# Output projection and MLP feature-major in three token groups, with both post norms per group

## The chip, the cores and the metric

The kernel is one program on the 8 cores of a Trainium2 chip. Each core works on half a sequence of a batch of four, 1024 tokens; no core waits for another. Every core has TensorE (PE: matmuls, with PEld its weight loads), VectorE (DVE), ScalarE (ACT), GpSimd (POOL) and SyncE (SP), and 16 DMA engines. Here POOL issues the weight loads, with a cast from float32 to bfloat16, and SP nearly all other transfers. The metric is the device time of the slowest core in microseconds.

## The reference

A decoder block: a mixing sub-layer (one input projection, a convolution module and sparse attention, two gated projections that are merged), the output projection, a norm and a residual add, then an MLP with a norm before and after. The change touches what begins with `merged @ w_out`:

```python
def rms_norm(x, g):
    xf = x.astype(jnp.float32)
    y = xf * lax.rsqrt(jnp.mean(xf * xf, axis=-1, keepdims=True) + NORM_EPS)
    return (y * g.astype(jnp.float32)).astype(x.dtype)
...
    merged = jax.nn.sigmoid(gate_a) * y_conv + jax.nn.sigmoid(gate_b) * y_attn
    x = x + rms_norm(merged @ w_out, norm_mix_post)
    h = rms_norm(x, norm_mlp_pre)
    h = jnp.square(jax.nn.relu(h @ w_up)) @ w_down
    return x + rms_norm(h, norm_mlp_post)
```

The model width is 4096 and the MLP width 16384. Each norm's mean runs over the 4096 features of one token, so all feature chunks of a token must be there before its norm is known.

## The kernel before

Instructions are written out engine by engine in program order. `K.op`, `K.group` and `K.dma` put the needed semaphore waits ahead of each (`Buf` objects hold who wrote and who reads), so each engine's order and each DMA queue's order is the order in the program. A weight block is 128 x 4096, 1 MB in bfloat16; `load_w` puts it into one of four `wslots` through POOL's queue. There are eight PSUM banks.

Phases A0, A1, B and D (input projection, convolution, attention, merge) stay as they are. `phase_DE` then makes `mergedT`, features on the partitions, in 32 chunks of 1024 tokens. From there:

- The output projection E is token-major (`tm_proj`): a block of `mergedT` (128 features x 128 tokens) is the stationary operand, 512 columns of weights move, and the eight banks hold eight token tiles. It runs over 8 column groups x 4 weight blocks. `evacE` copies a bank to `zst`, ScalarE sums its squares into `ssq`, and SP stores to `p_z`. A barrier ends it.
- `norm_T` with `pre` (from `make_pre`) takes the eight token tiles in turn: it loads x and z (2 MB each), scales, adds, stores the new x to `p_x1`, squares, norms, and transposes on TensorE into `hT`, features on the partitions. A barrier ends it.
- The MLP runs in four quarters (`qf`). The up projection (`proj_fm`, feature-major) has weights stationary and 512 tokens of `hT` moving, 32 chunks x 2 groups; `evacF` writes the squared relu to `actq`. The down projection is token-major again (`tm_proj`), and `evacG` adds the partial sum from `p_acc` and stores it back. A barrier ends it.
- The last norm takes the eight token tiles in turn, with loads of x and y (2 MB each) and a store of 2 MB to `out`, three buffers each.

In phase A1 one projection already runs feature-major with three groups of 352 tokens (`tg3`, line 362), and in phase A0 (line 362 with `uc`, and `own_norm`) feature-major norms with float32 sums over partitions on TensorE (`rstd_of`, lines 380 to 386) run beside weight loads.

Of the kernel before, what the change touches and what calls it, by code (L numbers as in the profile page):

```python
# [16 lines left out]
NT = 8  # L17
# [116 lines left out]
def build_nc():  # L134
# [8 lines left out]
    xo = din("xo", [T, D])  # L143
# [6 lines left out]
    w_out_t = din("w_out_t", [8, 4, 128, D])  # L150
    w_up_t = din("w_up_t", [128, 128, D])
    w_dn_t = din("w_dn_t", [4, 8, 4, 128, D])
    gains = din("gains", [4, D])
# [15 lines left out]
    out = nc.dram_tensor("out", [T, D], F32, kind="ExternalOutput").ap()  # L169
# [7 lines left out]
    p_z = dscr("p_z", [T, D])  # L177
    p_x1 = dscr("p_x1", [T, D])
    p_acc = dscr("p_acc", [T, D])
# [30 lines left out]
    def load_w(src):  # L210
        i = wctr[0] % 4
        wctr[0] += 1
        K.dma(pool, wslots[i][:], src, w=[wslotB[i]], max_dma_last_dim=8192)
        return wslots[i], wslotB[i]

    def norm_T(src, gB, gBb, dstT, dstB, ntiles, xt, xtB, ubs, ubBs, st, stB, pre=None):
        for i in range(ntiles):
            x_t, x_b = xt[i % 2], xtB[i % 2]
            K.dma(sp, x_t[:], src[i * 128:(i + 1) * 128, :], w=[x_b])
            if pre is not None:  # L220
                pre(i, x_t, x_b)
            s_t = st[:, (i % 2) * 4:(i % 2) * 4 + 4]
            s_b = stB[i % 2]
            ub, ubB = ubs[i % 2], ubBs[i % 2]
            K.op(act, lambda: nc.scalar.activation(out=ub[:], in_=x_t[:], func=AF.Square,
                                                   accum_out=s_t[:, 0:1]), r=[x_b], w=[ubB, s_b])
            K.op(act, lambda: nc.scalar.activation(out=s_t[:, 1:2], in_=s_t[:, 0:1], func=AF.Sqrt,
                                                   scale=1.0 / D, bias=epsn[:, 0:1]), r=[constB], w=[s_b])
            K.op(dve, lambda: nc.vector.reciprocal(out=s_t[:, 2:3], in_=s_t[:, 1:2]), w=[s_b])
            K.op(dve, lambda: nc.vector.scalar_tensor_tensor(out=ub[:], in0=x_t[:], scalar=s_t[:, 2:3],  # L230
                                                             op0=ALU.mult, in1=gB, op1=ALU.mult),
                 r=[x_b, s_b, gBb], w=[ubB])
            for g in range(4):
                bk = 4 + g
                pst = banks[bk][:].bitcast(BF16)
                fns = []
                for j in range(8):
                    kc = g * 8 + j
                    fns.append(lambda kc=kc, j=j, pst=pst: nc.tensor.transpose(
                        out=pst[:, j * 128:(j + 1) * 128], in_=ub[:, kc * 128:(kc + 1) * 128], identity=idb[:]))  # L240
                K.group(pe, fns, r=[ubB, constB], w=[bankB[bk]])
                dst = dstT[:, g * 8:(g + 1) * 8, i * 128:(i + 1) * 128]
                srcv = pst.rearrange("p (a b) -> p a b", a=8)
                dB_ = dstB[g] if isinstance(dstB, list) else dstB
                if g % 2 == 0:
                    K.op(dve, lambda: nc.vector.tensor_copy(out=dst, in_=srcv), r=[bankB[bk]], w=[dB_])
                else:
                    K.op(act, lambda: nc.scalar.copy(out=dst, in_=srcv), r=[bankB[bk]], w=[dB_])

    def proj_fm(wsrcs, rhsT, rhsB, nkc, tok_groups, evac, bank0=0, after_chunk=None):  # L250
        cnt = 0
        for ci, src in enumerate(wsrcs):
            if nkc == 32:
                wt, wb = load_w(src)
            else:
                i = wctr[0] % 4
                wctr[0] += 1
                K.dma(pool, wslots[i][:, 0:nkc * 128], src, w=[wslotB[i]], max_dma_last_dim=8192)
                wt, wb = wslots[i], wslotB[i]
            for gi, grp in enumerate(tok_groups):  # L260
                lo, n = grp[0], grp[1]
                rT, rB = (grp[2], grp[3]) if len(grp) == 4 else (rhsT, rhsB)
                bk = bank0 + (cnt % 4)
                cnt += 1
                fns = []
                for kc in range(nkc):
                    fns.append(lambda kc=kc, bk=bk, wt=wt, lo=lo, n=n, rT=rT: nc.tensor.matmul(  # L267
                        banks[bk][:, 0:n], wt[:, kc * 128:(kc + 1) * 128], rT[:, kc, lo:lo + n],
                        start=(kc == 0), stop=(kc == nkc - 1)))
                K.group(pe, fns, r=[wb] + (rB if isinstance(rB, list) else [rB]), w=[bankB[bk]])  # L270
                evac(ci, gi, banks[bk], bankB[bk], lo, n)
            if after_chunk is not None:
                after_chunk()
# [12 lines left out]
    ssq = nc.alloc_sbuf_tensor("ssq", [128, NT, 8], F32)  # L286
    ssqB = Buf("ssq")
# [744 lines left out]
    def tm_proj(wsrc_of, lhsT, lhsB, nkb, evac, pre_cg=None):  # L1032
        for cg in range(8):
            if pre_cg is not None:
                pre_cg(cg)
            for kb in range(nkb):
                wt, wb = load_w(wsrc_of(cg, kb))
                for tt in range(NT):
                    fns = [lambda k8=k8, tt=tt, wt=wt, kb=kb: nc.tensor.matmul(  # L1039
                        banks[tt][:, 0:512], lhsT[:, kb * 8 + k8, tt * 128:(tt + 1) * 128], wt[:, k8 * 512:(k8 + 1) * 512],  # L1040
                        start=(kb == 0 and k8 == 0), stop=(kb == nkb - 1 and k8 == 7)) for k8 in range(8)]
                    K.group(pe, fns, r=[wb, lhsB[kb] if isinstance(lhsB, list) else lhsB], w=[bankB[tt]])
            for tt in range(NT):
                evac(cg, tt, banks[tt], bankB[tt])

    def phase_DE():
        mergedT = Tile("mergedT", [128, KC, T], BF16, 0)
        mgB = mergedT.buf()
# [4 lines left out]
        for c in range(32):  # L1053
# [260 lines left out]
```

How the kernel before makes its waits and increments, by code:

```python
    def wait(self, t):  # L51
        if t is None:
            return
        s, v = t
        if s is self.sem and self.name == "pe":
            return
        if self.seen.get(id(s), 0) >= v:
            return
        self.eng.wait_ge(s.h, v)
        self.seen[id(s)] = v
# [30 lines left out]
    def op(self, q, fn, r=(), w=()):  # L91
        self._deps(q, r, w)
        inst = fn()
        q.sem.n += 1
        inst.then_inc(q.sem.h, 1)
        t = (q.sem, q.sem.n)
        self._commit(t, r, w)
        return t
# [1 line left out]
    def group(self, q, fns, r=(), w=()):  # L100
        self._deps(q, r, w)
        inst = None
        for fn in fns:
            inst = fn()
        q.sem.n += 1
        inst.then_inc(q.sem.h, 1)
        t = (q.sem, q.sem.n)
        self._commit(t, r, w)
        return t
# [1 line left out]
    def dma(self, q, out, in_, r=(), w=(), **kw):  # L111
        self._deps(q, r, w)
        ring = self.dsems[id(q)]
        i = self.dnext[id(q)]
        self.dnext[id(q)] = (i + 1) % len(ring)
        s = ring[i]
        if s.n:
            q.wait((s, s.n))
        inst = q.eng.dma_start(out=out, in_=in_, **kw)
        s.n += 16
        inst.then_inc(s.h, 16)
        t = (s, s.n)
        self._commit(t, r, w)
        return t
```

## Time and profile before

| | us |
|---|---|
| median of 3 runs (7764.49 to 7765.16) | 7764.86 |
| the profiled execution | 7782.41 |
| its span, on the slowest core (6) | 7780.7 |
| spans of the eight cores | 7725.5 to 7780.7 |
| TensorE busy with matmuls in the span | 7157.7 (92%) |
| VectorE, ScalarE busy | 2201.2 (28%), 958.8 (12%) |

The span is the time from the first to the last instruction of a core; the execution's own time is that of its slowest core with 1.7 us around it. A duration in the rows below comes from this one execution, on core 6 where nothing else is said. Matmuls overlap one another, so the mean of one is longer than their pace; the pace is a stretch divided by the matmuls in it. In the records of core 6 some 2 in 100 matmuls are missing, in those of core 2 none in the stretches shown. Between the phases the end of one phase and the start of the next are read from the timeline.

### The profile page before, as it was taken

Reading aid. Unit: us, or ns where it says so; the run is one execution under the profiler, and the core shown is the slowest. Engines: PE = TensorE matmul, PEld = TensorE weight load, DVE = VectorE, ACT = ScalarE, POOL = GpSimd, SP = SyncE. Lnnn points to the kernel's source line nnn. Section 1 sums busy time; section 2 is a strip of 40 time slices with the busy share of each in tenths; the row PEclk is TensorE's granted clock in tenths of the full one; section 3 lists DMA queues with packets and bytes.
Section 4 is the critical chain, followed back from the end, with each engine's and each line's share of the span. In section 5 each row is a group of like instructions: output and inputs, shape, how many; then the busy total and the mean of one; then the engine's idle time right before and its main releaser. Section 6 shows DMA issues by size and latency. Waiting matters only on the chain.

```text
span 7780.7 us, 94173 instructions; the slowest of 8 cores (7725.5 to 7780.7 us)
## 1 busy us (share of the span) xinstructions
PE 7157.7 (92%) x35337; PEld 3427.2 (44%) x35978; DVE 2201.2 (28%) x3693; ACT 958.8 (12%) x1826; POOL 365.5 (5%) x547
## 2 busy tenths in 40 slices
PE   7799999899999999999639999999999999999991
PEld 2366544444454444444224444444444444444440
DVE  4468855334444412211241000100010000100004
ACT  2100000223333320001120000000000000000000
POOL 0000000000000000000000000000000000000000
PEclk9999999899999999999769999999999999999985
DMA  8944545543333345555564455544664456544658
GB/s 199 231 85 84 109 82 101 131 86 82 79 69 82 69 113 115 114 116 116 162 203 76 77 109 110 110 77 98 143 160 76 76 128 154 120 77 87 155 121 281
DMA packets 299358, 907.19 MB, mean 117 GB/s; under 512 B 27008, under 2 KB 67840, under 8 KB 292384
## 3 DMA queue, kind: packets, MB, share of 16 engines
q0 software_dynamic: 136048, 542.30, 39.1%
q1 hardware_dynamic: 162864, 358.84, 13.7%
q8 instruction: 294, 4.82, 0.3%
q14 instruction: 152, 1.25, 0.1%
HBM read 1243.01 MB, written 166.72 MB: 181 GB/s over the span
## 4 chain that ended last, share of the span: by engine, by line
PE 85%; DMA 6%; DVE 4%; issue 2%; ACT 1%; SPq 1%; DVEq 0%; ACTq 0%; POOL 0%; POOLq 0%
PE bank L1039 29%; PE bank L267 23%; PE bank L362 22%; PE bank L1070 6%; DMA xs_67<-xo_t 2%; PE bank L839 2%; PE bank L606 2%; PE bank L817 1%; DMA zf_71<-p_acc 1%; DMA p_kv<-sgb_70 1%; SPq L119 1%; DVE obf_12100 L878 1%; DMA out<-xf_68 0%; DVE zt L1108 0%; DMA xs_67<-xc_t 0%
## 5 line engine op out<-in xcount | busy, mean ns | idle before, releaser
L362 PE MATMUL bank<-uT_65,wslot 128*128 128x512 bf16 (+1 forms) x9643 | 1977.6, 363 | 47.3 <-DVE uT_65 L467 26.3
L1039 PE MATMUL bank<-wslot,actq 128*128 128x512 bf16 x8028 | 1789.3, 383 | 9.1
L267 PE MATMUL bank<-hT,wslot 128*128 128x512 bf16 x8028 | 1761.5, 379 | 22.7 <-DMA wslot<-w_up_t 14.1
L362 PEld LDWEIGHTS bank<-uT_65,wslot 128*128 128x128 bf16 x9792 | 968.2, 99 | 982.1 <-issue 91.0
L1039 PEld LDWEIGHTS bank<-wslot,actq 128*128 128x128 bf16 x8192 | 808.5, 99 | 989.2 <-issue 97.0
L267 PEld LDWEIGHTS bank<-hT,wslot 128*128 128x128 bf16 x8192 | 801.9, 98 | 981.5 <-issue 16.1
L1153 DVE TENSOR_TENSOR actq<-rl 128x512 bf16<-128x512 f32 x256 | 177.1, 692 | 1610.3 <-ACT rl L1152 1610.3
L514 DVE SCALAR_TENSOR_TENSOR yb_2668<-glu_2667,cps,yb_2668 128x1024 f32<-128x1024 f32 x480 | 615.9, 1283 | 44.1 <-DVE yb_2668 L514 0.9
L1152 ACT ACTIVATE rl<-bank 128x512 f32<-128x512 f32 x256 | 152.8, 597 | 2956.6 <-PE bank L267 2956.6
L1164 DVE TENSOR_TENSOR ost<-bank,part 128x512 f32<-128x512 f32 x192 | 131.5, 691 | 1222.3 <-PE bank L1039 1133.8
L1039 PE MATMUL bank<-wslot,mergedT_29074 128*128 128x512 bf16 x2007 | 440.0, 379 | 3.9 <-DVE mergedT_29074 L1079 1.7
L820 ACT ACTIVATE emt_12097<-bank 128x512 bf16<-128x512 f32 (+1 forms) x736 | 343.4, 519 | 371.8 <-PE bank L817 253.9
L1039 PEld LDWEIGHTS bank<-wslot,mergedT_29074 128*128 128x128 bf16 x2048 | 200.3, 98 | 243.6 <-issue 2.2
L119 POOL DMA_DIRECT2D wslot<-w_in_t x170 | 117.5, 696 | 2690.3 <-PE bank L362 1361.1
L362 PE MATMUL bank<-uc_66,wslot 128*128 128x512 bf16 x1066 | 234.5, 379 | 2.0 <-DMA wslot<-w_in_t 0.8
L1070 PE MATMUL bank<-convT_28413,wslot 128*128 128x512 bf16 x1004 | 230.1, 379 | 1.1
L1070 PE MATMUL bank<-attnT_28414,wslot 128*128 128x512 bf16 x1003 | 229.9, 379 | 1.1
L831 DVE TENSOR_TENSOR emt_12097<-emt_12097,msk_12090 128x512 bf16<-128x512 bf16 x448 | 171.7, 394 | 198.0 <-ACT emt_12097 L820 187.4
L839 PE MATMUL bank<-Rs_12096,emt_12097 128*128 128x129 bf16 x1600 | 160.2, 221 | 15.3 <-DVE obf_12100 L878 8.2
L1018 DVE TENSOR_SCALAR sgb_12089<-sgt_12088 128x512 bf16<-128x512 f32 x128 | 61.9, 484 | 384.8 <-ACT sgt_12088 L1017 340.1
L119 POOL DMA_DIRECT2D wslot<-w_dn_t x128 | 89.9, 702 | 1695.9 <-PE bank L1039 1442.8
L119 POOL DMA_DIRECT2D wslot<-w_up_t x128 | 89.9, 703 | 1651.5 <-PE bank L267 1436.6
(180 smaller groups left out, 2974.2 us busy)
## 6 DMA issues: line engine op xcount, KB each, us to landing
wslot<-w_in_t POOLq DMA_DIRECT2D x158, 1024.0 KB, 8.6
wslot<-w_up_t POOLq DMA_DIRECT2D x128, 1024.0 KB, 8.1
wslot<-w_dn_t POOLq DMA_DIRECT2D x128, 1024.0 KB, 8.8
p_acc<-ost SPq DMA_DIRECT2D x256, 256.0 KB, 5.4
part<-p_acc SPq DMA_DIRECT2D x192, 256.0 KB, 10.3
xs_67<-xo_t SPq DMA_DIRECT2D x64, 528.0 KB, 10.6
wslot<-w_out_t POOLq DMA_DIRECT2D x32, 1024.0 KB, 8.7
xs_67<-xc_t SPq DMA_DIRECT2D x32, 512.0 KB, 5.5
```

What stands on the lines that cost most here:

```text
L119: inst = q.eng.dma_start(out=out, in_=in_, **kw)
L267: fns.append(lambda kc=kc, bk=bk, wt=wt, lo=lo, n=n, rT=rT: nc.tensor.matmul(banks[bk][:, 0:n], wt[:, kc * 128:(kc + 1) * 128], rT[:, kc, ...
L362: fns = [lambda kc=kc, bk=bk: nc.tensor.matmul(bk[:, 0:n], wt[:, kc * 128:(kc + 1) * 128], rhs[:, kc, lo:lo + n], start=(kc == 0), stop=(k ...
L514: K.op(dve, lambda: nc.vector.scalar_tensor_tensor(out=y_, in0=u_[:, 2 + j:2 + j + T], scalar=cps[:, c, j:j + 1], in1=y_, op0=ALU.mult, op ...
L606: fns.append(lambda l=l, rhs=rhs: nc.tensor.matmul(bk[:, 0:127], w1[:, l * 256 + hc * 128:l * 256 + hc * 128 + 128], rhs, start=(l == 0), ...
L820: K.op(act, lambda: nc.scalar.activation(out=e[:, lo:hi], in_=bk[:, lo:hi], func=AF.Exp, scale=SCALE), r=[bb], w=[eB])
L831: K.op(dve, lambda: nc.vector.tensor_tensor(out=e[:, lo:hi], in0=e[:, lo:hi], in1=msk[:, j.jt, lo:hi], op=ALU.mult), r=[mskB[j.jt]], w=[eB])
L839: fns = [lambda qt=qt: nc.tensor.matmul(OB[qt // 2][:, (qt % 2) * OC:(qt % 2) * OC + j.ncol], e[:, qt * 128:(qt + 1) * 128], j.R, start=(q ...
L1039: fns = [lambda k8=k8, tt=tt, wt=wt, kb=kb: nc.tensor.matmul(banks[tt][:, 0:512], lhsT[:, kb * 8 + k8, tt * 128:(tt + 1) * 128], wt[:, k8 ...
L1070: fns = [lambda kc=kc: nc.tensor.matmul(bk[:, 0:512], wt[:, kc * 128:(kc + 1) * 128], rhs[:, kc, sl], start=(kc == 0), stop=(kc == 15)) fo ...
L1152: K.op(act, lambda: nc.scalar.activation(out=rl[:, i, :], in_=bank[:, 0:512], func=AF.Relu), r=[bb], w=[rlB[i]])
L1153: K.op(dve, lambda: nc.vector.tensor_tensor(out=actq[:, ci, lo:lo + n], in0=rl[:, i, :], in1=rl[:, i, :], op=ALU.mult), r=[rlB[i]], w=[aqB ...
```

## The change

Everything from the output projection to the end becomes feature-major: the weight block is stationary, tokens move, and the result has features on the partitions. `xo`, `gains`, `p_z`, `p_x1`, `out` and the weights' layouts on the host follow; x comes from `xo_t`, the gains from `gv`. No transposes are left. The 1024 tokens form three groups `G3` of 352, 336 and 336, and `dense3` makes one chunk of 128 output features for one group.

In E, and in the last quarter's down projection, the chunks come in the order of `staggered`: chunk i for all groups, then chunk 16 + i for group 0 alone, i from 0 to 15; then chunks 16 to 27 for groups 1 and 2, with their weights loaded a second time; then chunks 28 to 31 for group 1, then for group 2. So group 0 is complete after 32 entries. The first eight chunks of the up projection run group by group, with four of their weight blocks in extra tiles `wx`; all others run chunk by chunk over the three groups.

`prep(gi)` is a generator with the norm after E for one group, the residual add, and the MLP's input (written over `merged` in place, without its norm factor, which `evacF` applies). `final(gi)` is the last norm of one group. Both go over 32 feature chunks, and each needs a float32 sum over partitions on TensorE first (`rstd_part`). They stand in a list `bg`; `tick(k)` puts their next k steps into the program after a `dense3`. A generator is worked off before the next one begins. Squares are summed at each evacuation (`square_into`).

The diff, cut to its core; removed are `norm_T`, `proj_fm`, `tm_proj`, `make_pre`, `phase_F` and the second half of `phase_DE`, shown above:

```diff
+    def dense3(wt, wb, rhs, gi, c, evac, rB, mid=None):
+        lo, n = G3[gi]
+        bk, bb = next_bank()
+        step = KC // len(rB)
+        for i, bs in enumerate(rB):
+            fns = [lambda kc=kc: nc.tensor.matmul(bk[:, 0:n], wt[:, kc * 128:(kc + 1) * 128], rhs[:, kc, lo:lo + n],
+                                                  start=(kc == 0), stop=(kc == KC - 1)) for kc in range(i * step, (i + 1) * step)]
+            t = K.group(pe, fns, r=[wb] + bs, w=[bb])
+        if mid is not None:
+            mid()
+        evac(c, gi, bk, bb, lo, n)
+        return t
+
+    def staggered():
+        sched = []
+        for i in range(16):
+            sched += [(i, [0, 1, 2]), (16 + i, [0])]
+        return sched + [(c, [1, 2]) for c in range(16, 28)]
...
+    def rstd_part(acc, accB, sl, n):
+        bk, bb = next_bank()
+        K.op(pe, lambda: nc.tensor.matmul(bk[:, 0:n], onesf[:], acc[:, sl], start=True, stop=True), r=[accB, ccB], w=[bb])
+        K.op(act, lambda: nc.scalar.activation(out=acc[:, sl], in_=bk[:, 0:n], func=AF.Sqrt, scale=1.0 / D,
+                                               bias=epsn[:, 0:1]), r=[bb, constB], w=[accB])
+        K.op(dve, lambda: nc.vector.reciprocal(out=acc[:, sl], in_=acc[:, sl]), w=[accB])
...
+        def evacE(c, gi, bk, bb, lo, n):
...
+            K.op(dve, lambda: nc.vector.tensor_copy(out=dst, in_=bk[:, 0:n]), r=[bb], w=[dB])
+            if gi > 0:
+                K.dma(sp, p_z[c, :, sl], dst, r=[dB], w=[pzB[c][gi]])
+            square_into(acc1, acc1B[gi], dst, dB, sl, n, nacc1[gi] == 0)
...
+        def prep(gi, tE):
...
+            if gi == 0:
+                xr, xrB, zr, zrB, nr, ahead = xs, xsB, None, None, 5, 3
+            else:
+                (xr, zr, xrB, zrB), nr, ahead = big, 8, 6
...
+            for _ in range(ahead):
+                load_x()
+                load_z()
+            held = []
+            for _ in range(4):
+                yield
+            rstd_part(acc1, acc1B[gi], sl, n)
+            yield
+            for kc in range(KC):
+                if kc + ahead < KC:
+                    load_x()
+                    load_z()
...
+                K.op(dve, lambda: nc.vector.scalar_tensor_tensor(out=z_, in0=z_, scalar=gv[:, 1, kc:kc + 1], in1=acc1[:, sl],
+                                                                 op0=ALU.mult, op1=ALU.mult), r=[acc1B[gi], constB], w=[zB])
+                K.op(dve, lambda: nc.vector.tensor_tensor(out=x_, in0=x_, in1=z_, op=ALU.add), r=[zB], w=[xB])
+                while held:
+                    held.pop()()
+                square_into(acc2, acc2B[gi], x_, xB, sl, n, kc == 0, held)
+                K.op(act, lambda: nc.scalar.activation(out=mh[:, kc, sl], in_=x_, func=AF.Identity, scale=gv[:, 2, kc:kc + 1]),
+                     r=[xB, constB], w=[hb])
+                K.dma(sp, p_x1[kc, :, sl], x_, r=[xB], w=[px1B[kc][gi]])
+                yield
...
+        sched = staggered()
+        for i, (c, gs) in enumerate(sched):
+            wt, wb = load_w(w_out_t[c])
+            for gi in gs:
+                t = dense3(wt, wb, mh, gi, c, evacE, [[mgB]])
+                tick(2)
+            if i == 31:
+                bg.append(prep(0, t))
+        ws = [load_w(w_out_t[c]) for c in range(28, 32)]
+        upw = [load_w(w_up_t[c], (wx[c].t, wxB[c])) for c in range(4)]
+        for gi in (1, 2):
+            for c in range(28, 32):
+                t = dense3(*ws[c - 28], mh, gi, c, evacE, [[mgB]])
+                tick(3)
+            bg.append(prep(gi, t))
...
+        for gi in range(3):
+            if gi == 2:
+                drain()
+            for c in range(8):
+                if gi == 1 and c == 0:
+                    while len(bg) > 1:
+                        tick(1)
+                lo, n = G3[gi]
+                mid = (lambda: rstd_part(acc2, acc2B[gi], slice(lo, lo + n), n)) if c == 0 else None
+                dense3(*upw[c], mh, gi, c, evacF, [[b] for b in hB[gi]], mid)
+                tick(3)
...
+            def final(gi):
...
+                for _ in range(6):
+                    load_x1()
+                for _ in range(4 if gi else 6):
+                    load_y()
+                yield
+                yield
+                yield
+                rstd_part(acc3, acc3B[gi], sl, n)
+                yield
+                for c in range(KC):
+                    if c + 6 < KC:
+                        load_x1()
+                    while len(yq) < min(KC, c + 13):
+                        load_y()
+                    (x_, xB), (y_, yB) = xq[c], yq[c]
+                    K.op(dve, lambda: nc.vector.scalar_tensor_tensor(out=y_, in0=y_, scalar=gv[:, 3, c:c + 1], in1=acc3[:, sl],
+                                                                     op0=ALU.mult, op1=ALU.mult), r=[acc3B[gi], constB], w=[yB])
+                    K.op(dve, lambda: nc.vector.tensor_tensor(out=x_, in0=x_, in1=y_, op=ALU.add), r=[yB], w=[xB])
+                    K.dma(sp, out[c, :, sl], x_, r=[xB])
+                    yield
...
+            if last:
+                ws = [load_w(w_dn_t[qf, c]) for c in range(28, 32)]
+                for gi in (1, 2):
+                    for c in range(28, 32):
+                        dense3(*ws[c - 28], actq[0], gi, c, evacG, aq8)
+                        tick(3)
+                    bg.append(final(gi))
+                drain()
```

In `final`, x and the output share eight buffers `xf`, and y has sixteen. For group 0, z and y stay in SBUF (`zg`, `yg`); for the others they go through `p_z` and `p_y3`.

## Rows read from the trace of the kernel before

**Rows 1.** The page's slices: busy tenths of PE and DVE, granted clock in tenths.
```profile
PE   7799999899999999999639999999999999999991
...
DVE  4468855334444412211241000100010000100004
...
PEclk9999999899999999999769999999999999999985
```

**Rows 2.** The page's chain that ended last, share of the span by engine.
```profile
PE 85%; DMA 6%; DVE 4%; issue 2%; ACT 1%; SPq 1%; DVEq 0%; ACTq 0%; POOL 0%; POOLq 0%
```

**Rows 3.** Timeline of PE around the first norm: start us, us, instructions.
```profile
3779.83 26.50 PE L1039 MATMUL bank<-wslot,mergedT_29074 128*128 128x512 bf16 x120
...
4040.87 34.31 PE L267 MATMUL bank<-hT,wslot 128*128 128x512 bf16 x148 [14.07 <-DMA wslot<-w_up_t]
```

**Rows 4.** Timeline of the last norm: start us, us, engine, line.
```profile
7599.61 8.58 PE L1039 MATMUL bank<-wslot,actq 128*128 128x512 bf16 x32
...
7635.63 4.49 DVE L1108 SCALAR_TENSOR_TENSOR zf_70<-zf_70,stf,gF 128x4096 f32<-128x4096 f32 x1 [21.34 <-DMA zf_70<-p_acc]
7640.29 4.42 DVE L1110 TENSOR_TENSOR xf_67<-xf_67,zf_70 128x4096 f32<-128x4096 f32 x1 [0.17 <-DVE zf_70 L1108]
...
7768.24 0.53 POOL L119 DMA_DIRECT2D out<-xf_68  x1 [12.65 <-DVE xf_68 L1110]
```

**Rows 5.** PE windows, core 5, then core 7: us, busy (count), clock, DMA.
```profile
7450.00:7500.00 50.00, 50.00 (x233) 1.00 0.64 150
...
7350.00:7400.00 50.00, 50.00 (x233) 1.00 0.69 150
7450.00:7500.00 50.00, 50.00 (x192) 0.81 0.62 146
```

**Rows 6.** Windows of PE, core 2: us, busy (matmuls), clock, DMA share, GB/s.
```profile
450.00:850.00 400.00, 400.00 (x2683) 1.00 0.45 83
4100.00:4400.00 300.00, 300.00 (x1391) 1.00 0.43 76
```

**Rows 7.** Timeline of PE in phase A0, 250 to 405 us.
```profile
254.23 3.86 PE L380 MATMUL bank<-acco_69,onesf 128*128 128x352 f32 x6 [31.52 <-DVE acco_69 L411]
...
369.68 7.07 PE L362 MATMUL bank<-uc_66,wslot 128*128 128x512 bf16 x32 [0.75 <-DMA wslot<-w_in_t]
```

**Rows 8.** Instructions by line: xcount | busy us, mean ns | idle before.
```profile
L514 DVE SCALAR_TENSOR_TENSOR yb_2668<-glu_2667,cps,yb_2668 128x1024 f32<-128x1024 f32 x480 | 615.9, 1283 | 44.1 <-DVE yb_2668 L514 0.9
...
L664 DVE TENSOR_TENSOR glu_2667<-bank,sgs_2671 128x352 f32<-128x352 f32 x48 | 25.2, 524 | 78.5 <-ACT sgs_2671 L662 78.5
...
L1108 DVE SCALAR_TENSOR_TENSOR zf_70<-zf_70,stf,gF 128x4096 f32<-128x4096 f32 x3 | 13.5, 4485 | 38.1 <-DMA zf_70<-p_acc 38.1
...
L386 DVE RECIPROCAL acco_69<-acco_69 128x352 f32<-128x352 f32 x3 | 6.8, 2314 | 1.3 <-ACT acco_69 L384 1.3
...
L384 ACT ACTIVATE acco_69<-bank,epsn 128x352 f32<-128x352 f32 x3 | 1.7, 554 | 4.4 <-PE bank L380 4.4
```

**Rows 9.** Tile p_acc: issue ns min/median/max on SP; landing of its transfers.
```profile
L119 SPq DMA_DIRECT2D p_acc<-ost x256: 319/320/327, 4528.4 to 7609.4; - x128
...
DMA to landing us min/median/max: 2.0/7.7/54.4
```

**Rows 10.** DMA of the whole span: one queue's share; issues, KB, median landing us.
```profile
q0 software_dynamic: 136048, 542.30, 39.1%
...
p_acc<-ost SPq DMA_DIRECT2D x256, 256.0 KB, 5.4
...
p_q<-sgb_2672 SPq DMA_DIRECT2D x32, 128.0 KB, 2.2
```

**Rows 11.** DMA of the stretch 300 to 403 us, phase A0.
```profile
q1 hardware_dynamic: 4175, 11.58, 35.2%
...
xs_67<-xo_t SPq DMA_DIRECT2D x17, 528.0 KB, 21.0
```

**Rows 12.** Window of the last norm: busy of five engines, clock, DMA share, GB/s.
```profile
7600.00:7781.00 181.00, 8.19 (x32) 3.15 (x29) 76.70 (x37) 5.97 (x18) 4.29 (x8) 0.52 0.87 298
```

More of the change, by code:

```diff
@@ L1 @@
-from contextlib import ExitStack
 import numpy as np
@@ L149, in build_nc @@
     w_ao_t = din("w_ao_t", [32, 128, 16 * 128])
[L150 removed]
+    w_out_t = din("w_out_t", [32, 128, D])
     w_up_t = din("w_up_t", [128, 128, D])
[L152 to L153 removed]
+    w_dn_t = din("w_dn_t", [4, 32, 128, D])
     convp = din("convp", [128, 16, 34])
@@ L168, in build_nc @@
     identf = din("identf", [128, 128])
-    out = nc.dram_tensor("out", [T, D], F32, kind="ExternalOutput").ap()
+    out = nc.dram_tensor("out", [KC, 128, T], F32, kind="ExternalOutput").ap()
     p_q = dscr("p_q", [16, 128, T], BF16)
@@ L176, in build_nc @@
     p_conv = dscr("p_conv", [16, 128, T], BF16)
-    p_z = dscr("p_z", [T, D])
-    p_x1 = dscr("p_x1", [T, D])
-    p_acc = dscr("p_acc", [T, D])
+    p_z = dscr("p_z", [KC, 128, T])
+    p_x1 = dscr("p_x1", [KC, 128, T])
+    p_y3 = dscr("p_y3", [KC, 128, T])
     p_y = dscr("p_y", [16, 128, T])
@@ L208, in build_nc @@
     K.dma(sp, idf[:], identf[:, :], w=[constB])
[L210 to L273, printed above, removed]
@@ L275, in build_nc, with load_w @@
+    def load_w(src, slot=None):
+        if slot is None:
+            i = wctr[0] % 4
+            wctr[0] += 1
+            slot = (wslots[i], wslotB[i])
+        K.dma(pool, slot[0][:], src, w=[slot[1]], max_dma_last_dim=8192)
+        return slot
     epsn = nc.alloc_sbuf_tensor("epsn", [128, 2], F32)
@@ L1030, in build_nc, with phase_D @@
     dt = phase_B()
[L1032 to L1048, printed above, removed]
+    G3 = [(0, 352), (352, 336), (688, 336)]
+    XA = KC * T * 2
+    ZG = KC * G3[0][1] * 4
+    WX = XA + ZG
+    RS2 = WX + 4 * 8192
+    MLP0 = XA + KC * T * 2
+    goff_ = gatesT_off - base
+    def dense3(wt, wb, rhs, gi, c, evac, rB, mid=None):
[15 more added lines that the diff above has]
+        return sched + [(c, [1, 2]) for c in range(16, 28)]
+    def phase_D():
+        merged = Tile("merged", [128, KC, T], BF16, 0)
+        mgB = merged.buf()
         convT, attnT, gat, tmp = dt["convT"], dt["attnT"], dt["gat"], dt["tmp"]
@@ L1195, in build_nc @@
+    merged, mgB = phase_D()
+    phase_EF(merged, mgB)
     K.barrier()
@@ L1303, in make_in_maps, with unpack @@
     return maps
+def unpack(out):
+    return np.asarray(out, np.float32).reshape(D, T).T
 def kernel(**inputs):
@@ L1311 @@
         b, h = c // 2, c % 2
-        outp[b, h * T:(h + 1) * T] = np.asarray(res.results[c]["out"], np.float32)
+        outp[b, h * T:(h + 1) * T] = np.asarray(res.results[c]["out"], np.float32).reshape(D, T).T
     return outp
```

326 lines of the change are left out of this document (202 added, 124 removed).

## The prediction

> **What bounds the kernel now.** I read the slices first. TensorE is nine tenths busy almost everywhere and its clock is granted in full; in the half that the change touches there are two holes, halfway (the digits 6 and 3) and at the very end [rows 1]. The chain by line agrees: 85% of the span is TensorE [rows 2]. So there are two ways to gain, fewer matmul microseconds or smaller holes. The timeline gives the holes their size. The last matmul of the output projection ends at 3779.83 + 26.50 = 3806.3 and the first of the up projection starts at 4040.9 [rows 3]: 234.5 us, in which `norm_T` with its `pre` goes through eight token tiles one after the other. The last matmul ends at 7599.61 + 8.58 = 7608.2 and the span at 7780.7 [rows 4]: 172.5 us for the last norm. Together 407.0 us is what a change of these norms can give back at most; the matmuls between run back to back.
>
> Core 7, and core 6, the slowest, like it (the 8 in its last clock digits [rows 1]), ended at a granted clock of 0.81 while core 5 of the same die had 1.00 [rows 5], so the profiled execution (7782.4 us) is longer than the median of the runs (7764.9). I work the change out on the profile and take it from the median.
>
> **Matmuls get narrower.** Before, each pair of weight block and K step is 512 moving columns, twice for 1024 tokens. After, `dense3` makes three of 352, 336 and 336. A core with complete records shows 400 us / 2683 = 149.1 ns for 352 columns and 300 / 1391 = 215.7 ns for 512 [rows 6]; the line through both gives 0.416 ns a column and 142.4 ns for 336. Three cost 433.9 ns and two cost 431.4. There are 32 x (32 + 128 + 128) = 9216 such sets, so +23 us. I cost token-major against feature-major at nothing else on TensorE: weight loads lie beside either width, or the two paces would not differ by the columns alone.
>
> Nine `rstd_part` (three norms, three groups) are new on TensorE. Three such fp32 sums took 3.86 us in phase A0 [rows 7]: 1.3 each, 12 us for nine; some fall into waits, so +8. The evacuations, one or two VectorE operations of some 0.5 us and one of ScalarE in a group of 4.56 us, I cost at nothing: VectorE is at 0 to 2 tenths between the holes [rows 1], and eight PSUM banks buffer what comes late.
>
> **The loop that sets the norms.** `prep` and `final` walk over 32 feature chunks; this loop decides the change. On VectorE a chunk of `prep` is one scaled multiply and two adds of 336 columns. From the rows of the same forms [rows 8], 1283 ns at 1024 and 4485 at 4096 columns make 566 at 336, and 524 at 352 makes 508: 1.58 us. Between dependent ones lie 0.17 (7635.63 + 4.49 to 7640.29 [rows 4]), which makes 1.75, and with an evacuation of 0.53 for every three chunks 1.93. On the SP queue a chunk issues a load of x, one of z and a store. With eight buffers and loads six ahead, the load waits until the store of two chunks earlier has landed. Two chunks thus take one landing and three issues of 0.32 to 0.42 us [rows 9], some 1.2 us: step = (landing + 1.2) / 2. The landing of a 172 KB store does not stand in the trace. The nearest rows are 256 KB stores: at least 2.0 us [rows 9], median 5.4, the latter next to weight loads [rows 10]. During `prep` of groups 1 and 2 and in the tail hardly a weight is loaded, but two loads lie in the queue ahead of each store, so I take 3.0, near the low end: a step of 2.1 us. The bounds are 1.6 (landing 2.0; VectorE's 1.93 holds in `prep`) and 3.3 (landing 5.4).
>
> The Trainium skill, page "DMA: Bandwidth & Descriptors", section "Anatomy of one DMA — SWDGE (gpsimd) path", counts 2.0 us fixed and bytes over 436 GB/s for each DMA, and its section "Bandwidth" advises at least 1 MiB a DMA, which speaks against 172 KB pieces. By that price (an estimate, and for the other queue) a store lands in 2.4 us, the step is 1.8 and the sum below would be -199 us, 7566. The 5.4 us median disagrees with it.
>
> **Group 0 of the first norm** has cover: after `sched` item 31, 24 groups of 4.56 us (32 x 142.4 ns) and eight more follow, 146 us, and `prep(0)` needs 32 x 2.1 = 67. What it costs is DMA. In 24 groups, 109 us, there are 12 weight loads; a load of 1 MB takes 39.1% x 7780.7 / 517 = 5.9 us of all sixteen engines (the queue's 542.3 MB are 517 such loads [rows 10]), 71 us. Also 4.1 MB of z and 11.5 MB of x loads and stores, at 11.58 MB in 35.2% of 103 us [rows 11] 49 us: 120 wanted, 109 there. The last down projection has the same order with partial sums in and out, 71 + 62. But in that stretch of A0 the engines were full and TensorE waited 0.75 us for weights [rows 7], and the eight banks hold 36 us of groups. Between 0 and 40 us for both, I take +18. The re-read of 16 weight chunks in each staggered order is in these loads.
>
> **Groups 1 and 2 are not covered.** `prep(1)` begins when E's group 1 ends. TensorE reaches its sum after two groups of group 2 (9.1 us); with 1.3 for it, 0.55 for the root and 2.3 for the reciprocal [rows 7, 8] the first chunk starts at 13.3 and the last ends at 13.3 + 67.2 = 80.5. TensorE's other work is 18.2 (group 2), 38.2 (up, group 0, eight chunks at 4.77), two sums and seven eighths of group 1's first chunk (4.0; it waits in eighths): 63.0. It waits 17.5. `prep(2)` starts only when `prep(1)` has ended, its sum stands after group 1's second chunk (10.6 us with root and reciprocal), and its chunks end at 77.8; group 1's remaining work with four microseconds of group 2 is 39.1: a wait of 38.7. Behind these waits on TensorE stands all the rest of the up projection. After a wait this long the clock starts low: before, the first 148 recorded up matmuls took 34.31 us [rows 3], and 215.7 ns each would make 32.6 (2 in 100 records are missing); 2 us each time. Together +60 in place of 234.5.
>
> **The new tail.** After the last matmul 24 chunks of group 1 are left, since the last four groups have 12 ticks, four of them before the first chunk, and all 32 of group 2: 56 x 2.1 = 118. The switch between them (loads, sum, root, reciprocal) costs 7, the last evacuation 2, the last store and the end 8 (12.5 after a 2 MB store [rows 4]): 135 in place of 172.5. VectorE alone would need 566 + 508 + 170 ns a chunk, 70; the bytes, 149 pieces of 172 KB, 86 us at the 298 GB/s of the old tail [rows 12], so neither sets it at this step.
>
> **The sum**: -407 + 23 + 8 + 18 + 60 + 135 = -163 us, 7619 for the profiled execution and 7764.9 - 163 = 7602 for the runs. A microsecond more of step costs 32 + 32 + 56 = 120 us.
>
> **Rivals.**
> *The norms are shorter.* Stores land in 2.0 us with little else queued: `prep` is held by VectorE at 1.93 (-11), the tail at 1.6 (-28), and the queues suffice (-18): -220, 7545. For it: `p_q`, a smaller store, landed in 2.2 at the median [rows 10]. Against: two loads precede each store.
> *The other side: the store's landing holds the loop.* At 5.4 us the step is 3.3, the sum -163 + 144 = -19, 7746; with the full 40 of DMA, 7768. It turns slower from a step of 2.1 + 163/120 = 3.5, a landing of 5.7. For it: that is the median with weights in flight [rows 10], and in A0 with full queues landings reached 21 [rows 11]. Against: no weights are loaded during these loops.
> *The clock.* Core 7 went from 233 matmuls in 50 us to 192 at 0.81 with the same work [rows 5], 21% more, at neither of the two levels of 1.2 and 2.4 GHz, and core 6 likewise. After the change there are 4.0 ms of matmuls here, with smaller rests; from 776 us of them at 0.81 on, the gain is gone; all of it would be 8440. Against: core 6 was dense from 4041 to 7400 us with its clock digits at 9 throughout [rows 1].
> The Trainium skill, page "TensorE: Matmul & The Clock Gate", section "Part 1: The HAM clock gate", says that three cores of a die in dense matmuls bring the whole die to 13/16 of 2.4 GHz. The trace disagrees: core 5 of that die kept 1.00 beside core 7's 0.81 [rows 5].
>
> **How the numbers follow.** Forecast, steps of 1.9 to 2.6 (7560 to 7665): 0.50. Shorter norms, 7500 to 7560: 0.27. A slow loop, from 7665 up: 0.16, of it 0.09 still faster, 0.03 same, 0.04 slower. Clock: 0.05, slower. The last 0.02 is open. Some 0.2% (15 us) is what a measurement tells from no change. Faster 0.87, same 0.04, slower 0.09. The range 7530 to 7720 leaves a tenth below (it cuts the shorter-norm case) and a tenth above.
>
> **What would show it.** Right: matmuls of 149 and 142 ns; two TensorE waits in the first eight up chunks of about 18 and 39 us, on `prep`'s products; SP waiting for stores of `p_x1` and `out`; the last matmul some 135 us before the end. Wrong: a step other than 2.1 us between stores of the tail, landings above 5, TensorE waiting for `wslot` in the staggered halves, or a granted clock of 0.81 for long.

## The result and the profile after

The changed kernel takes 7688.6 to 7700.6 us (runs in which one die's cores show a lower granted clock are left out here and below), against 7764.86 before: a ratio of 0.9906, 95% interval 0.9887 to 0.9926. It is faster, as forecast, but by under 1%: some 73 us by the ratio, where 163 were forecast. The profiled execution took 7688.8 us; its slowest core is core 3 with a span of 7687.1.

The slices of the page after:

```profile
PE   7789999999999999999859999999999999999992
...
DVE  4468855424444422322361111111111111111234
...
PEclk9999999899999999999979999999999999999996
DMA  8944544533333355567974455445764467544898
```

The hole halfway is an 8 and a 5 in place of 6 and 3 [rows 1]; the last slice is still nearly empty. The DMA line is at 9 in the slice of the 8, at 7 in that of the 5, and at 8, 9 and 8 in the last three.

The windows of core 3 show the stretches apart (us; busy us and count of PE, PEld, DVE, ACT and POOL; clock; DMA share; GB/s):

```profile
3368.00:3681.00 313.00, 312.57 (x2145) 210.06 (x2146) 66.92 (x130) 32.31 (x66) 23.15 (x33) 1.00 0.71 135
3681.00:3866.00 185.00, 145.83 (x931) 94.50 (x930) 77.34 (x153) 45.24 (x95) 12.65 (x18) 0.91 0.94 191
3866.00:4045.00 179.00, 103.86 (x650) 65.35 (x649) 111.75 (x217) 71.46 (x153) 0.71 (x1) 0.76 0.72 197
...
4397.00:7064.00 2667.00, 2667.00 (x18431) 1803.20 (x18429) 295.64 (x576) 140.26 (x288) 134.79 (x192) 1.00 0.54 108
7064.00:7372.00 308.00, 308.00 (x2116) 206.79 (x2114) 66.09 (x128) 32.30 (x66) 23.18 (x33) 1.00 0.81 165
7372.00:7540.00 168.00, 146.41 (x967) 96.42 (x964) 67.19 (x130) 15.35 (x32) 8.43 (x12) 0.94 0.97 223
7540.00:7687.00 147.00, 1.46 (x2) 0.50 (x2) 64.93 (x128) 1.02 (x2) 0.00 (x0) 0.52 0.78 209
```

From the top: the output projection until group 0 is complete, no loss; the rest of it beside `prep(0)`, 39 us without a matmul, DMA engines 0.94 busy; the first up chunks beside `prep(1)` and `prep(2)`, 75 us without one; 2.7 ms without a gap; the last down projection, dense until group 0 is complete; the rest of it beside `final(0)`, 22 us lost, DMA 0.97; and the tail.

What TensorE of core 3 waited for from 3300 us to the end (total us, times, longest):

```profile
PE bank L978 <- ACT merged_29074 L1140: 75.1, 10, 9.5
PE bank L978 <- DVE zsE_32227 L1081: 36.1, 11, 14.0
PE bank L978 <- DVE ost_39243 L1264: 21.3, 6, 6.5
PE bank L1031 <- DVE acc_55_32225 L1064: 9.0, 2, 5.9
```

L1140 is `prep`'s product, L1081 and L1264 are the evacuations of the output and of the last down projection (their banks were not free), L1064 is the sum of squares ahead of `rstd_part`.

The cores differ in these rows. In the output projection the wait for `zsE` and the wait for the sum in `acc` behind it trade places: 36.1 and 3.1 us on core 3, 21.2 and 28.8 on core 1. Together they are 34.6 to 50.0 us on the eight cores, 43.7 in the mean. So where the waits of two kernels are compared below, means over the eight cores stand beside the rows of the slowest core; after the change they are 70.8 us for `prep`'s products and 23.0 for `ost`.

Line by line on the timeline of core 3: the output projection runs from 3368.4 to 3866.2, 497.8 us where 1024 sets of 433.9 ns make 444.3; the first up quarter takes 530.6 to 4396.8, 86.3 above its matmuls; the next 2667.5 are 1.6 above; the last down projection ends at 7539.9, 31.2 above; the tail is 147.2. On the same core, start of the output projection to end of span went from 7758.1 - 3369.1 = 4389.0 to 4318.7: -70.3 us.

| term of the sum | forecast | measured |
|---|---|---|
| holes removed | -407 | -407 [rows 3, 4] |
| narrower matmuls | +23 | +23 + 1.6 |
| nine sums on TensorE | +8 | in the next three rows |
| staggered halves | +18 | +53.5 + 31.2 |
| first up chunks | +60 | +86.3 |
| tail | +135 | +147.2 |
| sum | -163 | -64 |

(The holes are those of core 6 before, so the sum misses core 3's -70 by 6.)

### The profile page after: what moved, and what is told of

Its sections match the earlier page's. It is cut to its first block, busy times and chain, and to the rows that moved or that the text cites. A ratio compares the mean times of both kernels' runs of the same rounds, so it can differ in the third digit from the quotient of the medians.

```text
span 7687.1 us, 117491 instructions; the slowest of 8 cores (7661.5 to 7687.1 us)
## 1 busy us (share of the span) xinstructions
PE 7197.5 (94%) x44956; PEld 4305.4 (56%) x44956; DVE 2399.3 (31%) x4557; ACT 1035.1 (13%) x2035; POOL 379.4 (5%) x563
## 4 chain that ended last, share of the span: by engine, by line
PE 82%; DMA 10%; DVE 3%; issue 2%; SPq 1%; ACT 1%; DVEq 0%; ACTq 0%
PE bank L978 49%; PE bank L295 22%; PE bank L1016 6%; DMA xs_67<-xo_t 2%; DMA out<-xf_66611 2%; PE bank L772 2%; PE bank L539 2%; PE bank L750 1%; SPq L118 1%; DMA p_x<-xsE_32226 1%; DMA p_x<-xs_61_36933 1%; DMA p_kv<-sgb_70 1%; DVE obf_12100 L811 1%; DMA xsE_32226<-xo_t 1%; DMA xs_67<-xc_t 0%
## 5 line engine op out<-in xcount | busy, mean ns | idle before, releaser
L978 PE MATMUL bank<-merged_29074,wslot 128*128 128x336 bf16 (+1 forms) x14976 | 2180.9, 309 | 37.8 <-DVE zsE_32227 L1081 36.1
L978 PEld LDWEIGHTS bank<-merged_29074,wslot 128*128 128x128 bf16 x14976 | 1468.5, 98 | 749.8 <-issue 42.6
L978 PE MATMUL bank<-actq_37230,wslot 128*128 128x352 bf16 (+1 forms) x12288 | 1787.5, 309 | 21.5 <-DVE ost_39243 L1264 21.3
L978 PEld LDWEIGHTS bank<-actq_37230,wslot 128*128 128x128 bf16 x12288 | 1204.2, 98 | 604.2 <-issue 24.8
L295 PEld LDWEIGHTS bank<-uT_65,wslot 128*128 128x128 bf16 x9792 | 968.7, 99 | 985.2 <-issue 98.1
L1184 DVE SCALAR_TENSOR_TENSOR rlE_32229<-bank,acc_60_32230 128x336 f32<-128x336 f32 (+1 forms) x384 | 197.0, 513 | 1510.1 <-PE bank L978 1509.7
L1189 ACT ACTIVATE actq_37230<-rlE_32229 128x336 bf16<-128x336 f32 (+1 forms) x384 | 186.9, 487 | 2862.8 <-DVE rlE_32229 L1184 2862.6
L1264 DVE TENSOR_TENSOR ost_39243<-bank,part_39242 128x336 f32<-128x336 f32 (+1 forms) x256 | 130.9, 511 | 893.3 <-PE bank L978 891.4
L295 PEld LDWEIGHTS bank<-uc_66,wslot 128*128 128x128 bf16 x1088 | 106.3, 98 | 131.4 <-issue 4.0
L1261 DVE COPY ost_39243<-bank 128x336 f32<-128x336 f32 (+1 forms) x96 | 49.3, 513 | 395.3 <-PE bank L978 395.3
```

Source lines behind the costliest of these rows:

```text
L295: fns = [lambda kc=kc, bk=bk: nc.tensor.matmul(bk[:, 0:n], wt[:, kc * 128:(kc + 1) * 128], rhs[:, kc, lo:lo + n], start=(kc == 0), stop=(k ...
L978: fns = [lambda kc=kc: nc.tensor.matmul(bk[:, 0:n], wt[:, kc * 128:(kc + 1) * 128], rhs[:, kc, lo:lo + n], start=(kc == 0), stop=(kc == KC ...
L1184: K.op(dve, lambda: nc.vector.scalar_tensor_tensor(out=rl[:, i, 0:n], in0=bk[:, 0:n], scalar=0.0, in1=acc2[:, sl], op0=ALU.max, op1=ALU.mu ...
L1189: K.op(act, lambda: nc.scalar.activation(out=actq[0][:, cq, sl], in_=rl[:, i, 0:n], func=AF.Square), r=[rlB[i]], w=[aqB[0][cq]])
L1264: K.op(dve, lambda: nc.vector.tensor_tensor(out=dst, in0=bk[:, 0:n], in1=part[:, k, 0:n], op=ALU.add), r=[bb, partB[k]], w=[dB])
```

## Experiments

**The theories.** Queue: one loop of loads, VectorE and a store goes round; a load waits for the landing of the store that had its buffer, so buffers less loads in flight set the pace, and VectorE, waiting in order for x, lets evacuations come late. Bytes: the DMA engines are full in the stretch, and only fewer bytes, or bytes elsewhere, help. (Bytes stand for the engines' time: by the first two rows below, a MB of q0, the weight loads, took 63.5% of 185 us / 18.74 = 6.3 us of all sixteen engines, a MB of q1 3.4.) For the staggered halves, for `prep` and for the tail either could hold.

What speaks for bytes in the output projection's second half (3681 to 3866 us), DMA of core 3 (queue: packets, MB, share; then issues, KB, median us to landing):

```profile
q0 software_dynamic: 4863, 18.74, 63.5%
q1 hardware_dynamic: 13258, 16.35, 29.8%
...
wslot<-w_out_t POOLq DMA_DIRECT2D x11, 1024.0 KB, 12.3
p_x<-xsE_32226 SPq DMA_DIRECT2D x32, 176.0 KB, 9.0
xsE_32226<-xo_t SPq DMA_DIRECT2D x29, 176.0 KB, 8.0
```

and for the queue, the waits of the same stretch (PE's row stands above):

```profile
DVE xsE_32226 L1136 <- DMA xsE_32226<-xo_t: 71.5, 17, 11.7
```

A store of `prep(0)` lands in 9.0 us, where the prediction took 3.0, and VectorE stands 71.5 us of 185 at x. Where no weights are loaded, `prep(1)` and `prep(2)`, 3910 to 4029 us:

```profile
q1 hardware_dynamic: 21211, 25.34, 75.7%
...
p_x<-xs_61_36933 SPq DMA_DIRECT2D x52, 168.0 KB, 3.8
xs_61_36933<-xo_t SPq DMA_DIRECT2D x46, 168.0 KB, 3.7
zs_62_36934<-p_z SPq DMA_DIRECT2D x46, 168.0 KB, 3.8
```

**Four chunks ahead in prep of groups 1 and 2.**

```diff
-                (xr, zr, xrB, zrB), nr, ahead = big, 8, 6
+                (xr, zr, xrB, zrB), nr, ahead = big, 8, 4
```

> Only prep of groups 1 and 2 changes: x and z are loaded 4 chunks ahead instead of 6, with the same 8 buffers, so a load waits for the store of four chunks earlier instead of two. Theory A (the landing of a store holds the loop, over buffers minus loads ahead): the step of 2.35 us falls to VectorE's 1.9, TensorE's ten waits in the first up chunks fall from 75 us to about 48, and the time to about 7663 us. Theory B (the bytes hold the loop, the DMA engines move what they can): the landings and the step stay, waits 75 us, 7690 us.

Measured: ratio to before 0.988 (0.9857 to 0.9902); 7681.0 to 7686.2 us. TensorE's waits on the slowest core, here core 1:

```profile
PE bank L978 <- ACT merged L1140: 47.3, 9, 6.2
PE bank L1031 <- DVE acc L1064: 30.3, 3, 22.2
```

Without a byte less, the waits for `prep` fall from 75 to 47, in the mean of the cores from 70.8 to 49.3: the queue's order held this loop. The ratio shows some 20 us, as much as the mean (its interval overlaps that of the change, so the waits carry the verdict); the 7663 expected for this theory had counted core 3's 28. The 22.2 us at a sum in `acc` are no work of the edit: core 1 waited 28.8 there after the change too, and in the mean the output projection's waits stay at 42.9 us.

**Two chunks ahead**, the same line with 2, asks whether the pace came from the landing or from fewer transfers in flight.

> prep of groups 1 and 2 with loads two chunks ahead (before: six; four gave 47 us of waits in place of 75). If the loop is held from both sides (a store must land within the buffers that no load holds, a load must land within the chunks it is ahead: (3.7 + 1.2) / 2 = 2.45 us a chunk for two ahead): waits for prep's products of 75 to 90 us again, 7685 to 7705. If the gain of four came from fewer transfers in flight and quicker landings: waits of 45 or fewer, 7650 to 7680.

Measured: one execution, 7711.74 us, and waits of

```profile
PE bank L978 <- ACT merged L1140: 81.5, 12, 8.3
```

In the mean of the cores the waits are 76.6 us. So two is as bad as six, and four is the best of the three: the loop is held from both sides. The starts of TensorE's eighths (four chunks each) on the timeline give the step, first six ahead, then four (in the kernel with both edits, below):

```profile
3910.83 1.28 PE L978 MATMUL bank<-merged_29074,wx_51_32221 128*128 128x336 bf16 x4 [3.94 <-ACT merged_29074 L1140]
...
3950.57 1.28 PE L978 MATMUL bank<-merged_29074,wx_51_32221 128*128 128x336 bf16 x4 [9.49 <-ACT merged_29074 L1140]
```

```profile
3921.81 1.28 PE L978 MATMUL bank<-merged,wx 128*128 128x336 bf16 x4 [5.07 <-ACT merged L1140]
...
3949.59 1.28 PE L978 MATMUL bank<-merged,wx 128*128 128x336 bf16 x4 [5.47 <-ACT merged L1140]
```

Sixteen chunks: 39.74 / 16 = 2.48 us and 27.78 / 16 = 1.74. The prediction's formula with the measured landing gives (3.8 + 1.2) / 2 = 2.5 for six. For four it would give (4.1 + 1.2) / 4 = 1.3; there VectorE is the limit, as the window of that kernel shows:

```profile
3921.00:3950.00 29.00, 5.52 (x18) 2.03 (x19) 25.21 (x55) 17.85 (x39) 0.00 (x0) 0.50 0.86 272
```

VectorE is busy for 25.21 of 29 us. Two ahead makes 2.2 (35.9 us from 3932.31 to 3968.25); the same formula for a load of x, landing in 3.8 there, gives 2.5.

**Four loads of x1 ahead in `final`.**

```diff
-                for _ in range(6):
+                for _ in range(4):
                     load_x1()
...
-                    if c + 6 < KC:
+                    if c + 4 < KC:
```

> Only final changes: x is loaded 4 chunks ahead instead of 6, with the same 8 buffers shared with the output. Theory A: the step of the tail falls from 2.3 us to 1.7 to 1.8, where three issues and the bytes come near; the 147 us from the last matmul to the end become about 117; the 27 us of waits in the last quarter's down projection become 15 or less; about 7650 us. Theory B: the down projection's waits stay (engines 0.97 busy there), the tail loses at most 10 us because its engines are 0.78 busy with landings that grow; 7680 to 7690 us.

Measured: ratio 0.9882 (0.9859 to 0.9904); 7678.5 to 7690.8 us. The last bank of the down projection is done at 7556.3 and the span ends at 7676.7: a tail of 120.4 us in place of 147.2. Its window:

```profile
7556.00:7677.00 121.00, 1.78 (x5) 0.50 (x2) 64.17 (x127) 1.02 (x2) 0.00 (x0) 0.52 0.91 258
```

The same bytes at 258 GB/s in place of 209, DMA at 0.91: this loop too was the queue's, and with 4 the bytes begin to hold it. In the staggered half before it, TensorE still waits 23.6 us for `ost`, 21.9 in the mean (23.0 after the change): what helps the tail does not help there. So each of the two expectations held for one half.

**Eight x buffers and four loads ahead for group 0's `prep`**, in place of five and three; the tile `rl` is made only later, to give room.

```diff
-                xr, xrB, zr, zrB, nr, ahead = xs, xsB, None, None, 5, 3
+                xr, xrB, zr, zrB, nr, ahead = None, xsB, None, None, 8, 4
```

> Only prep of group 0 changes: eight x buffers with loads 4 ahead, instead of five with 3 ahead (the three more lie where the up projection's rl stands later). Theory A: the landing of 9 us is spread over four steps instead of two, the step falls from 4.9 to 2.5 us, VectorE stays within what eight banks buffer, and the output projection loses most of its 53 us over the matmul pace: 15 left, about 7650 us. Theory B (the engines were 0.94 busy in that stretch and the bytes are the same): landings grow, the output projection stays within 10 us, 7680 to 7690 us.

Measured on the cores 4 to 7, whose granted clock was 0.966 to 0.969: spans of 7683 to 7695 us in the profile and of 7666 to 7688 in the shortest execution (7717.67, set by cores 0 to 3 at 0.961 to 0.962); after the change these four cores have 7662 to 7699. On core 4, waits of TensorE, and the DMA of the stretch 3681 to 3866:

```profile
PE bank L978 <- DVE zsE L1082: 33.8, 9, 13.2
```

```profile
xsE<-xo_t SPq DMA_DIRECT2D x32, 176.0 KB, 15.2
p_x<-xsE SPq DMA_DIRECT2D x32, 176.0 KB, 16.7
```

The stores land in 16.7 us where they took 9.0: more in flight mostly waits longer. The waits in the output projection are 35.3 us in the mean of these four cores, 41.2 after the change; the queue theory had most of the 53 going, down to 15. In this stretch it falls.

**One tick in place of two after each `dense3`** of the staggered orders spreads `prep(0)` and `final(0)` out.

```diff
-                tick(2)
+                tick(1)
```

> Only the pace of group 0's two norms changes: one step after each group instead of two, in the output projection's and the last down projection's staggered orders, so that half as many chunks of the norm stand ahead of each evacuation on VectorE and SP and the rest runs beside the last eight groups. Theory A: a step of 4.9 us now meets a group of 4.56, evacuations come nearly in time, the two staggered projections lose 53 and 31 us over the matmul pace down to 10 each: about 7625 us. Theory B: the same bytes have 146 us instead of 110, half of the loss goes: about 7650 us.

Measured: ratio 0.99 (0.9881 to 0.9919), 7697.6 to 7700.8, no gain over the change, which neither expectation had. Waits of TensorE:

```profile
PE bank L1031 <- DVE acc L1064: 78.6, 3, 49.8
...
PE bank L978 <- DVE ost L1264: 6.9, 3, 2.4
```

The row for `zsE` is gone and `ost` falls to 6.9. But work not done between the groups stands ahead of the next sum: 49.8 us at the end of the output projection, 14.3 and 14.6 at the end of the kernel. Whether late evacuations or a late sum, the loss has another name and is no smaller: 80.9 us of such waits in the mean of the cores, 72.8 after the change.

**The second weight loads left out.** In their second pass chunks 16 to 27 of both staggered orders take whatever block is in the slot: 24 loads of 1 MB are left out.

```diff
-            wt, wb = load_w(w_out_t[c])
+            wt, wb = load_w(w_out_t[c]) if i < 32 else next_w()
...
-                wt, wb = load_w(w_dn_t[qf, c])
+                wt, wb = next_w() if last and i > 31 else load_w(w_dn_t[qf, c])
```

> Leaves out the second load of the weights of chunks 16 to 27 in the two staggered orders (24 loads of 1 MB); groups 1 and 2 of these chunks multiply with whatever block stands in the slot. All waits, stores, loads of x and the order of the SP queue stay. If bytes set the second halves of the staggered orders (DMA share 0.94 to 0.97 there): the stores of group 0's prep land in about 4 us in place of 9.0, TensorE's waits for the evacuations in E (39 us after the change) fall below 10, those of the last down projection (21 us) below 6, and the time comes to 7630 to 7655, some 45 us below the changed kernel. If the queue's order sets them (a store must land before the next load may start, whatever else is moved): landings and waits stay within a third of what they were, and the time is 7675 to 7690.

Measured: 7641.21 in one execution, beside 7762.2 to 7769.6 of the kernel before on the same chip. Waits of TensorE, and DMA of the second half of the output projection (3690 to 3814 us):

```profile
PE bank L978 <- ACT merged L1145: 82.1, 11, 9.3
PE bank L978 <- DVE zsE L1086: 7.0, 1, 7.0
...
PE bank L978 <- DVE ost L1269: 1.3, 1, 1.3
```

```profile
q1 hardware_dynamic: 12313, 15.23, 41.8%
q0 software_dynamic: 1687, 6.52, 32.8%
...
p_x<-xsE SPq DMA_DIRECT2D x32, 176.0 KB, 2.5
```

With the same buffers and the same queue order, the stores land in 2.5 us in place of 9.0, and the evacuations are late by 8 us in place of 57. (The 7.0 for `zsE` end at 3859.8, in the first up chunks.) In the mean of the cores the waits for `zsE`, for the sum behind it and for `ost` go from 66.7 to 6.6, while those for `prep` grow from 70.8 to 78.2: 53 us less, and by its time this execution is some 50 us below the change. Bytes held the staggered halves.

**The four `wx` loads early.** They are issued at items 6, 12, 18 and 24 of the output projection, not at its end.

```diff
+            if i in (6, 12, 18, 24):
+                k = len(upw)
+                upw.append(load_w(w_up_t[k], (wx[k].t, wxB[k])))
...
-        upw = [load_w(w_up_t[c], (wx[c].t, wxB[c])) for c in range(4)]
```

> The four loads of w_up blocks 0 to 3 into the extra tiles wx are issued in the first 25 items of the output projection in place of its end. If bytes set E's second half: 4 x 5.9 = 24 us of DMA time leave a stretch that is 0.94 full for one that is 0.71 full, TensorE's waits in E fall from 39 to some 15 to 25, time 7670. If the queue's order sets it: the waits stay at 35 to 40, time 7685 to 7690.

Measured: 7664.66 in one execution. The waits in the output projection, `zsE` and the sum behind it, are halved, 20.9 us in the mean of the cores in place of 43.7; those of the last down projection, which the edit does not touch, stay (23.5 for 23.0). On the slowest core:

```profile
PE bank L978 <- DVE ost L1266: 24.0, 6, 8.9
PE bank L978 <- DVE zsE L1081: 18.8, 7, 5.3
```

No byte is saved here, only moved to where the DMA share was 0.71.

**The edits together.** First both "four ahead" edits:

> Both edits of one line together: prep of groups 1 and 2 runs four chunks ahead, and so does final with its loads of x1. The first removed 28 us of waits for prep's products, the second some 30 us of tail; they are in different stretches, so if the landing of the store over the free buffers holds both loops, they add: 7630 to 7645, below both kernels. If what one gave comes back elsewhere (DMA time saved in one stretch and spent in the next): 7660 to 7680.

Measured: ratio 0.9842 (0.9827 to 0.9858), 7635.5 to 7650.9. They add, within the intervals: 50 us under the change by the ratios, 20 and 19 alone. Waits for `prep` 51.5 on the slowest core (48.2 in the mean), tail 120.9 us. Then with the early loads:

> Both of these and the early loads of w_up 0 to 3. With bytes as the cause of E's waits: 15 to 24 us below the kernel without the early loads, 7610 to 7630. With the queue's order as their cause: the same time as without.

Measured: 7624.05 in one execution. The same kernel again:

> The kernel with all three edits (prep and final four chunks ahead, early loads of w_up 0 to 3) once more, since only one comparable execution of it stands (7624.05). If the three gains add (27 to 30, 30, some 20 of the changed kernel's 7688): 7605 to 7630, and TensorE's waits for the evacuations in E at 15 to 25 us, for prep's products at 45 to 50. If the early loads only move the wait: 7635 to 7645.

Measured: ratio 0.9814 (0.9792 to 0.9835), 7625.9 to 7636.4, the fastest of all: 144 us under the kernel before, twice the change's own gain. Waits of TensorE:

```profile
PE bank L978 <- ACT merged L1140: 56.1, 11, 6.0
PE bank L978 <- DVE zsE L1081: 21.5, 7, 4.9
PE bank L978 <- DVE ost L1266: 20.1, 7, 4.3
```

The waits in the output projection are 22.9 us in the mean, 43.3 with the first two edits alone; those for `prep` have grown from 48.2 to 56.5, where 45 to 50 were expected. So some 8 of the 20 us come back there; why was not looked into.

## Why the prediction was right in sign and wrong in size

*The holes and the width*: right. The page shows 400 us / 2766 = 144.6 ns in the dense stretch, the mean of the forecast 149.1 and twice 142.4:

```profile
4420.00:4820.00 400.00, 400.00 (x2766) 270.40 (x2765) 44.66 (x87) 0.00 (x0) 20.37 (x29) 1.00 0.55 114
```

By the ratio the kernel takes 7692 us, not 7602, and that is where the prediction put a slow loop (from 7665 up). The loops were slower, but 67 of the 99 us between the forecast sum and the measured one lie elsewhere, in group 0.

*Group 0 of the norms*: this is the step that failed, "Between 0 and 40 us for both, I take +18". It cost 84.7 with the sums in it, some 80 without. That more was wanted than there was room for, 120 us in 109, was seen; the error was what follows from that. "`prep(0)` needs 32 x 2.1 = 67" used a landing of 3.0 in a stretch that the same paragraph had found overfull. There stores landed in 9.0; by the loop's own formula, five buffers and three ahead, the step is (9.0 + 1.2) / 2 = 5.1 and the 32 chunks need 163 us, more than the 146 of cover; in the trace the stores are issued 4.7 us apart, from 3688.4 to 3834.1.

What cost time is not that `prep(0)` ended late but what VectorE, waiting for x in order, held behind it: `tick(2)` puts two such steps beside each group of 4.56 us, so evacuations fall behind. When 14 groups were done, VectorE had copied six; the eight banks were full and TensorE stopped for the first time, 65 us into the stretch:

```profile
3746.46 4.72 PE L978 MATMUL bank<-merged_29074,wslot 128*128 128x336 bf16 x32 [1.09 <-DVE zsE_32227 L1081]
```

Of the 53.5 us in the output projection 39.2 are waits on core 3; the rest is the two sums and groups that ran slower than 4.72 us behind a wait. The run without the second loads shows the cause: the landing goes to 2.5 and the waits go.

The stretch of phase A0 taken as the nearest row [rows 7, 11] was misread. There too VectorE stood at loads of x, for 71.1 of 103 us, with evacuations behind them. When TensorE had ended its 17 groups of 6.9 us at 376.7, twelve were evacuated: the eight banks held the other five, and no more groups followed. Then TensorE did wait for VectorE, for 26.3 of the same 103 us, in the row that follows the ones read:

```profile
403.04 2.21 PE L362 MATMUL bank<-uT_65,wslot 128*128 128x352 bf16 x7 [26.29 <-DVE uT_65 L467]
```

The four `wx` loads were not in the count at all: "12 weight loads" are chunks 16 to 27. In the 185 us of this stretch 18 weight loads were issued, 11 of `w_out`, four into `wx` and three of `w_up`; moving the four alone gave 23 us of waits back in the mean of the cores.

*Groups 1 and 2*: mechanism right, size low. Two waits on `prep`'s products, taken in eighths, on core 3: 38.6 and 36.6 us in place of 17.5 and 38.7. What was off is the landing, 3.8 for 3.0, and so the step, 2.48 for 2.1: with it the prediction's own working gives (13.3 + 79.4 - 63.0) + (10.6 + 79.4 - 39.1) = 80.6 us, and 75.1 were measured. The split between the two waits was not as worked out, and no run looked into that.

*The tail*: 147.2 for 135. The step was right: VectorE's chunks came 2.0 us apart in group 1 (7537.17 to 7599.24) and 2.2 in group 2 (7610.83 to 7678.50). The count was low: 62 chunks were left when the last matmul ended, not 56, since only two of group 1's were done by then, and six more at 2.1 are the 12 us. SP waited 51.5 us for stores of `out`, as forecast; they landed in 3.7 us, with which the formula gives 2.45, so that 2.1 came out in the mean is in part luck: the first chunks of each group ran at VectorE's pace of 1.2, on loads already there, and the later ones took 2.2 and some 2.6. The bound "the bytes, 86 us" is not reached even four ahead (120).

*Rivals*. The store's landing holds the loop: true in part, at 3.8 us, and it is what a one-line edit gives back. The shorter norms: did not happen, although without the second weight loads the stores of group 0 land in 2.5 us. The clock: did not happen; all eight cores show 0.967 to 0.969 over the span, and 1.00 in the dense stretch from 4397 to 7064. What the clock cost lies beside the waits: 32 matmuls of 336 columns took 4.72 us at the full clock and up to 7.36 behind a wait of 5.45; the granted clock was 0.91 and 0.76 where the waits lay.

The Trainium skill, page "DMA: Bandwidth & Descriptors", section "Anatomy of one DMA — SWDGE (gpsimd) path", fits 2.0 us and the bytes over 436 GB/s to a DMA of gpsimd's path; for a store of 176 KB on SP's queue that makes 2.4 us, an estimate. The runs agree only where the engines had room, 2.5 us at a share of 0.75; at 0.94 it was 9.0, and with eight buffers 16.7. (The prediction's -199 us by this price also let `prep` run at 1.8 us a chunk; with VectorE's own 1.93 it is -191.)

Open: of the some 20 us of waits for `ost` in the last down projection no run with all its loads gave more than 5 back without a later wait in their place; that they hang on the second loads there is shown by the run without them, an order that needs no second loads was not tried. Where one execution stands behind a time, the waits in its profile carry the verdict.

## What to carry to other kernels

Price the landing of a transfer in the stretch where it will run: sum the engines' time first. Where it came near the stretch, more buffers gave little here, and fewer or moved bytes gave the time back. In a ring where loads and stores share buffers, the loads ahead and the buffers left for stores are two sides of one loop; try the middle. A late load on an in-order engine is paid by whatever evacuation stands behind it, so look at what is queued there before calling a norm covered. And compare waits over all cores: one core's rows can differ more from the next core's than an edit moves them.

## What the hardware showed that was not expected

Landing time is no property of a store: 176 KB on one queue took 2.5, 9.0 or 16.7 us in the median, by what else was in flight. And fewer loads in flight moved more bytes: the tail went from 209 to 258 GB/s with four loads of x1 ahead in place of six, and the stretch of `prep` reached 272 where six ahead had

```profile
3910.00:3951.00 41.00, 5.54 (x18) 2.01 (x19) 26.40 (x55) 17.86 (x39) 0.00 (x0) 0.50 0.79 216
```

at a DMA share of 0.79: engines that look busy while a queue waits for a landing still have room.
